# Expert products of a mixture-of-experts stage as three float32r products, with weights split on chip

## The edit

Each expert's weights come in raw; ScalarE copies them to a float32r high part, VectorE subtracts to get the low part, and the same is done to the transposed rows and activations. Every float32 product becomes three float32r products. Row `p*8 + k` of w1 and w3 now goes to partition p, so that a partition's part is one run of 8 KB in DRAM (it was 8 runs of 1 KB); the columns of the normed rows are permuted to match, and the gain ln2 is applied there, by VectorE, where ScalarE scaled them before. Raw weights have three buffers. The loop is written out 32 times. Four tiles of PLE are computed in the out-projection and stored to DRAM with half of the transposed p; the last stage loads these and w_ple again and computes the other four. The tables for overflow are computed after the loop.

```diff
-        ring = [RQKV[:, u * 6144:(u + 1) * 6144] for u in range(2)]
-        PLE_EARLY, PLE_LATE = 3, 5
+        PLE_EARLY = 4
+        def load_w13(eng, e):
+            for a, w in ((0, w1), (1, w3)):
+                eng.dma_start(w13_raw[e % 3][:, a], w[e].rearrange("(p k) n -> p k n", k=KD)).then_inc(wa_loaded[e % 3][a], 16)
+        def high_w13(act, e, a):
+            act.wait_ge(wa_loaded[e % 3][a], 16 * (e // 3) + 16)
+            act.activation(w13_hi[e % 2][:, a], w13_raw[e % 3][:, a], ACT.Copy).then_inc(s["w13_hi"], 1)
+        def low_w13(dve, e, a):
+            dve.wait_ge(s["w13_hi"], 2 * e + a + 1)
+            dve.tensor_tensor(w13_lo[e % 3][:, a], w13_raw[e % 3][:, a], w13_hi[e % 2][:, a].bitcast(fp32), ALU.subtract).then_inc(s["w13_lo"], 1)
...
 # out-projection: sync
-                sp.dma_start(tokrow[0:E, :], ...)   # now issued by ScalarE
+                sp.wait_ge(s["dpT"], 2)
+                sp.dma_start(pT_d, pT[:, 4:8, :]).then_inc(s["dple_stored"], 16)
+                for t in range(PLE_EARLY):
+                    sp.wait_ge(s["dple"], t + 1)
+                    sp.dma_start(ple_d[t], ple[:, t, :]).then_inc(s["dple_stored"], 16)
+                sp.wait_ge(s["dple_stored"], 16 * 5)
+                load_w2(sp, 2)
 # out-projection: VectorE
-                        dve.reciprocal(stat[:, 18:19], stat[:, 17:18]).then_inc(s["dh_rstd"], 1)
+                        lk(dve.reciprocal(stat[:, 18:19], stat[:, 17:18]))
+                        dve.scalar_tensor_tensor(hn[t % 2].rearrange("q (k p) -> q k p", k=KD), h[:, t, :].rearrange("q (p k) -> q k p", k=KD),
+                                                 stat[:, 18:19], ln2b.rearrange("q (p k) -> q k p", k=KD), ALU.mult, ALU.mult).then_inc(s["dhn"], 1)
                 dve.tensor_copy(to_, idf).then_inc(s["didx"], 1)
+                for a in range(2):
+                    low_w13(dve, 0, a)
+                low_w2(dve, 0)
...
 # experts: sync
+                for e in range(E):
+                    if e + 3 < E:
+                        sp.wait_ge(s["eup_psum"], e + 1)
+                        load_w13(sp, e + 3)
+                    if e >= 1 and e + 2 < E:
+                        sp.wait_ge(s["ey_psum"], e)
+                        load_w2(sp, e + 2)
 # experts: ScalarE, one step
+                    act.wait_ge(s["eup_psum"], e + 1)
+                    act.activation(act_[e % 2], PS[:, 2 + e % 2, 0:F], ACT.Silu).then_inc(s["esilu"], 1)
+                    x_high(e + 1)
+                    high13(e + 2, 0)
+                    y_out(e - 1)
+                    act.activation(actT_hi[e % 2], PS[:, 4, 0:F], ACT.Copy).then_inc(s["eactT_hi"], 1)
+                    high13(e + 2, 1)
+                    high_w2(act, e + 1)
 # experts: VectorE, one step
+                    dve.tensor_tensor(act_[e % 2], act_[e % 2], PS[:, 2 + e % 2, F:2 * F], ALU.mult).then_inc(s["eact"], 1)
+                    x_low(e + 1)
+                    low_w13(dve, e + 2, 0)
+                    dve.tensor_tensor(actT_lo[e % 2], PS[:, 4, 0:F], actT_hi[e % 2].bitcast(fp32), ALU.subtract).then_inc(s["eactT_lo"], 1)
+                    low_w13(dve, e + 2, 1)
+                    low_w2(dve, e + 1)
 # experts: TensorE
+                def three(out_, a_hi, a_lo, b_hi, b_lo, first, last):
+                    pe.matmul(out_, a_hi, b_hi, start=first, stop=False)
+                    pe.matmul(out_, a_hi, b_lo, start=False, stop=False)
+                    return pe.matmul(out_, a_lo, b_hi, start=False, stop=last)
...
 # last stage: sync and TensorE
+                sp.dma_start(wple, w_ple.rearrange("(k p) n -> p k n", p=P)).then_inc(s["fwple_loaded"], 16)
+                sp.dma_start(pT[:, 4:8, :], pT_d).then_inc(s["fpT_loaded"], 16)
                 load_y(0)
                 load_y(1)
+                for t in range(PLE_EARLY):
+                    sp.dma_start(ple[:, t, :], ple_d[t]).then_inc(s["fple_loaded"], 16)
...
+                pe.wait_ge(s["fwple_loaded"], 16)
+                pe.wait_ge(s["fpT_loaded"], 16)
-                for t in range(PLE_LATE, NT):
+                for t in range(PLE_EARLY, NT):
```

More of the change, by code:

```diff
@@ L95, in trunk_kernel @@
         y_d = dram("y_scratch", [2 * S, D])
+        ple_d = dram("ple_scratch", [4, P, D])
+        pT_d = dram("pT_scratch", [P, 4 * PLE])
         R1 = sb("R1", [P, KD * COLS])
@@ L103, in trunk_kernel @@
         RQKV = sb("RQKV", [P, 20480])
+        with nc.sbuf_tensor("R3_r", [P, 8192], fp32r) as R3_r:
+            pass
         R3 = sb("R3", [P, 8192])
@@ L1090, in trunk_kernel, with w13_at, w2_at @@
         hnT = [slot[9][:, 0:1024], slot[9][:, 1024:2048]]
-        ring = [RQKV[:, u * 6144:(u + 1) * 6144] for u in range(2)]
-        w13r = [r[:, 0:4096].rearrange("p (k a n) -> p k a n", k=KD, a=2) for r in ring]
-        w2r = [r[:, 4096:].rearrange("p (k n) -> p k n", k=2) for r in ring]
+        ln2b = slot[0][:, 1024:2048]
+        def w13_at(r, at):
+            return r[:, at:at + 4096].rearrange("p (a k n) -> p a k n", a=2, k=KD)
+        def w2_at(r, at):
+            return r[:, at:at + 2048].rearrange("p (k n) -> p k n", k=2)
+        w13_raw = [w13_at(RQKV, 2048), w13_at(RQKV, 8192), w13_at(R3, 4096)]
+        w2_raw = [w2_at(RQKV, 6144), w2_at(RQKV, 0), w2_at(R3, 0)]
+        w13_lo = [w13_at(RQKV_r, 2048), w13_at(RQKV_r, 8192), w13_at(R3_r, 4096)]
+        w2_lo = [w2_at(RQKV_r, 6144), w2_at(RQKV_r, 0), w2_at(R3_r, 0)]
+        w13_hi = [w13_at(R2_r, 0), w13_at(RQKV_r, 12288)]
+        w2_hi = [w2_at(R2_r, 4096), w2_at(RQKV_r, 16384)]
         sm2 = sb("sm2", [P, 740])
@@ L1121, in trunk_kernel @@
                   "tok_stored", "tok_loaded", "tok_tr", "idx", "gexp", "pool", "dve", "msum", "zero"), "d")
[L1123 to L1128, removed]
@@ L1130, in load_w2 @@
-        def load_w2(eng, e, u):
-            eng.dma_start(w2r[u], w2[e].rearrange("(k p) n -> p k n", p=P)).then_inc(wb_loaded[u], 16)
+        wa_loaded = [[sem("w%d_loaded%d" % (1 + 2 * a, u)) for a in range(2)] for u in range(3)]
+        wb_loaded = [sem("w2_loaded%d" % u) for u in range(3)]
+        s.update({n: sem(n) for n in ("w13_hi", "w13_lo", "w2_hi", "w2_lo")})
+        def load_w13(eng, e):
+            for a, w in ((0, w1), (1, w3)):
+                eng.dma_start(w13_raw[e % 3][:, a], w[e].rearrange("(p k) n -> p k n", k=KD)).then_inc(wa_loaded[e % 3][a], 16)
@@ L1458, in _ @@
                 pe.transpose(PS[:, 6, 0:E], tokrow[0:E, :], ident[0:E, 0:E]).then_inc(s["dtok_tr"], 1)
[L1461 to L1470, removed]
-                  "y_stored"), "e")
[L1473 to L1488, removed]
+                embed(3)
+        xg = [R1[:, 8192:9216], R1[:, 9216:10240]]
+        yb = [R3[:, 2048:3072], R3[:, 3072:4096]]
+        xT_hi = [RQKV_r[:, 18432:19456], RQKV_r[:, 19456:20480]]
+        xT_lo = [R2_r[:, 6144:7168], R2_r[:, 7168:8192]]
+        act_ = [R2[:, 8192:8448], R2[:, 8448:8704]]
+        actT_hi = [R2_r[:, 8704:8960], R2_r[:, 8960:9216]]
+        actT_lo = [R2_r[:, 9216:9472], R2_r[:, 9472:9728]]
+        tokc, tokf = R2[:, 9728:9729], R2[:, 9729:9730]
+        o_from, o_to = R2[:, 9730:9731].bitcast(u32), R2[:, 9731:9732].bitcast(u32)
+        signals("e", ("dve", "xg_loaded0", "xg_loaded1", "xT_psum", "xT_hi", "xT_lo", "up_psum", "silu", "act", "actT_psum", "actT_hi", "actT_lo", "y_psum", "y",
+                  "y_stored"), "e")
         with nc.Block() as block:
@@ L1525, in _, with x_high, y_out @@
             def _(act):
-                def y_out(e, u, i):
+                def x_high(e):
+                    act.wait_ge(s["exT_psum"], e + 1)
+                    if e >= 2:
+                        act.wait_ge(s["eup_psum"], e - 1)
+                    act.activation(xT_hi[e % 2].rearrange("p (b n) -> p b n", b=2), PS[:, 0:2, :], ACT.Copy).then_inc(s["exT_hi"], 1)
+                def y_out(e):
                     act.wait_ge(s["ey_psum"], e + 1)
-                    if ge(e, 2):
+                    if e >= 2:
@@ L1541, in ple_out @@
[L1541 to L1548, removed]
+                    act.activation(yb[e % 2].rearrange("p (b n) -> p b n", b=2), PS[:, 5:7, :], ACT.Copy).then_inc(s["ey"], 1)
@@ new lines, in high13 @@
+                def high13(e, a):
+                    if e >= 2:
+                        act.wait_ge(s["eup_psum"], e - 1)
+                    high_w13(act, e, a)
+                x_high(0)
+                high13(1, 0)
+                high13(1, 1)
+                for e in range(E):
+                    act.wait_ge(s["eup_psum"], e + 1)
+                    if e >= 2:
+                        act.wait_ge(s["eactT_psum"], e - 1)
+                    act.activation(act_[e % 2], PS[:, 2 + e % 2, 0:F], ACT.Silu).then_inc(s["esilu"], 1)
+                    if e + 1 < E:
+                        x_high(e + 1)
+                    if e + 2 < E:
+                        high13(e + 2, 0)
+                    if e >= 1:
+                        y_out(e - 1)
```

(107 more changed lines are left out.)

154 lines of the change are left out of this document (65 added, 89 removed).

## What the kernel has to compute

```python
# one layer: T = 1024 tokens, D = 1024, 32 experts of width 256, top 2 of one group, all float32
h = h + mix @ w_out
xf = rms_norm(h, ln2)
g = argmax(xf @ w_rg + b_rg); e_idx, e_w = top-2 of (xf @ w_rexp + b_rexp) within group g
for each expert e, for the tokens that chose it:
    y = (silu(x @ w1[e]) * (x @ w3[e])) @ w2[e]       # w1, w3: 1024x256, w2: 256x1024
h = h + sum of the two y of a token, weighted by e_w
h = h + sigmoid(h @ w_pg + b_pg) * (p @ w_ple)        # p: 1024x256, w_ple: 256x1024
```

## Where the time went without the edit

| | us |
|---|---|
| time, median of 3 (1203.15 to 1203.97) | 1203.48 |
| the profiled execution's span | 1198.6 |
| TensorE busy | 1092.9 (91%) |
| VectorE busy | 476.9 (40%) |
| ScalarE busy | 293.3 (24%) |
| DMA moved | 171.24 MB, mean 143 GB/s |

### Profiler output for the unedited kernel

The page is one execution under the profiler, slowest core; times in us unless marked ns, Lnnn a source line. Parts: engine busy times, 40 slices in busy tenths (PEclk is TensorE's granted clock), DMA queues, the critical chain, the costliest instruction groups (busy, mean ns, idle before and its releaser), DMA issues. The chain is left out here.

```text
span 1198.6 us, 12829 instructions
## 1 busy us (share of the span) xinstructions
PE 1092.9 (91%) x4398; PEld 683.4 (57%) x4398; DVE 476.9 (40%) x994; ACT 293.3 (24%) x602; POOL 289.4 (24%) x497
## 2 busy tenths in 40 slices
PE   8999999958998896659999889999999999968997
PEld 4455555535776775627888544444444444425885
DVE  0222222235777767653555431221211212206653
ACT  1322332233333333063332311101101111014111
POOL 0233333342749880100011212112112121100000
PEclk9999999987998998879999799999999999998999
DMA  9000000001100006335012749989899999827331
GB/s 340 23 22 22 23 22 5 5 4 19 36 1 1 1 1 151 76 104 192 36 36 71 229 135 325 317 310 331 307 317 322 320 329 328 302 71 298 113 116 53
DMA packets 118331, 171.24 MB, mean 143 GB/s; under 512 B 21395, under 2 KB 95190, under 8 KB 118262
## 3 DMA queue, kind: packets, MB, share of 16 engines
q1 hardware_dynamic: 100240, 146.24, 36.5%
q0 software_dynamic: 9776, 16.94, 3.8%
q10 hardware_dynamic: 8262, 7.39, 2.1%
HBM read 158.27 MB, written 28.45 MB: 156 GB/s over the span
## 5 line engine op out<-in xcount | busy, mean ns | idle before, releaser
L1629 PE MATMUL PS<-RQKV,R 128*128 128x512 f32 x512 | 225.2, 593 | 2.2 <-issue 1.4
L1629 PEld LDWEIGHTS PS<-RQKV,R 128*128 128x128 f32 x512 | 94.8, 190 | 109.8 <-issue 108.7
L418 PE MATMUL PS<-R 128*128 128x480 f32 x336 | 138.7, 566 | 0.0
L1619 PE MATMUL PS<-RQKV,R 128*128 128x512 f32 x256 | 115.2, 593 | 0.8 <-ACT R L1540 0.8
L1520 POOL DMA_INDIRECT y_scratch<-R,sm x32 | 32.1, 1004 | 290.0 <-DVE R L1563 290.0
L1569 DVE TENSOR_TENSOR R<-R,PS 128x256 f32<-128x256 f32 x32 | 13.5, 421 | 219.3 <-ACT R L1536 219.3
L418 PEld LDWEIGHTS PS<-R 128*128 128x128 f32 x336 | 62.8, 190 | 66.2 <-issue 66.2
L770 PE MATMUL PS<-RQKV 96*128 96x512 f32 (+3 forms) x192 | 76.0, 507 | 2.1 <-PEq L80 2.1
L795 PE MATMUL PS<-RQKV,R 128*128 128x128 f32 x576 | 76.5, 279 | 1.2 <-DVE R L746 1.2
L700 ACT ACTIVATE R<-PS,small 128x128 f32<-128x128 f32 (+7 forms) x64 | 47.4, 740 | 118.6 <-DVE small L718 104.4
L1619 PEld LDWEIGHTS PS<-RQKV,R 128*128 128x128 f32 x256 | 46.2, 190 | 47.4 <-issue 46.4
(11 more groups left out here) (357 smaller groups left out, 1726.3 us busy)
## 6 DMA issues: line engine op xcount, KB each, us to landing
RQKV<-in_w_dram SPq DMA_DIRECT2D x96, 1024.0 KB, 7.3
R<-in_x_dram SPq DMA_DIRECT2D x16, 512.0 KB, 5.4
RQKV<-y_scratch SPq DMA_DIRECT2D x15, 512.0 KB, 5.1
R<-in_w_in_dram SPq DMA_DIRECT2D x8, 720.0 KB, 11.4
R<-in_w_out_dram SPq DMA_DIRECT2D x4, 1024.0 KB, 12.5
xf_scratch<-R SPq DMA_DIRECT2D x8, 512.0 KB, 3.4
R<-in_w_pg_dram ACTq DMA_DIRECT2D x8, 512.0 KB, 13.0
out_dram<-RQKV SPq DMA_DIRECT2D x8, 512.0 KB, 2.8
```

Of the source, the lines that this page charges most:

```text
L418: last = pe.matmul(zp[c], xT[t % 2][:, k * P:(k + 1) * P], win[:, k, c * ZC:(c + 1) * ZC], start=k == 0, stop=k == KD - 1)
L1619: last = pe.matmul(PS[:, 5 + b, :], actT[u][:, k * P:(k + 1) * P], w2r[u][:, k, b * 512:(b + 1) * 512], start=k == 0, stop=k == 1)
L1629: last = pe.matmul(PS[:, 2 + u, :], xgT[u][:, k * P:(k + 1) * P], w13r[u][:, k, :, :].rearrange("p a n -> p (a n)"), start=k == 0, stop=k ...
```

## Expected

TensorE, ScalarE, VectorE and DMA were each put at 9.2 to 9.5 us an expert, with waits 9.9 us a step. 1203.5 - 48 + 13 = 1168.5 us; predicted 1168 us, 8 times in 10 between 1148 and 1188 us.

## Measured

Run time went up by 0.76%.

The changed kernel took 1210.49 us (median of 4 runs, 1209.85 to 1214.12) beside 1203.32 us for the kernel before in the same series: a ratio of 1.0076, 95% interval 1.0056 to 1.0097. The forecast was 1168 us. The profiled execution had a span of 1208.1 us, before 1198.6 us.

What follows compares the result with a forecast made beforehand.

Steps and rivals of the forecast that it cites:

- 48 us gained in the expert loop: Expert loop: each of 32 experts was to save 1.5 us, 48 us together.
- 13 us lost at its ends: Around the loop: 5 us ahead of the first expert and 8 us in the last stage were to come back.
- TensorE's need: Expert loop: 36 float32r matmuls at 8.3 us, with the transposes 9.4 us an expert, where one took 11.40 us before.
- The other engines' need: Expert loop: ScalarE's copies about 9.2 us an expert, VectorE's subtractions and two small operations about 9.3 us.
- The loop's step: Expert loop: four resources between 9.2 and 9.5 us, each waiting for another in order, so 9.9 us a step.
- time for DMA: Expert loop: 3.6 MB an expert in 8 KB runs at 381 GB/s or more, 9.5 us.
- The DMA queues were nearly full before: Expert loop of the kernel before: 317 GB/s over 11.40 us, 3.6 MB an expert, was taken as nearly full queues.
- the way to a slower kernel that I named: 8 KB runs bring no higher rate, steps stay at 11.4 us: 1217 us; slower by over 0.2% had chance 0.05.
- The handoff: Before the first expert: VectorE subtracts expert 0's weights ahead of the barrier, some 7 us, little hidden, costing 5 us.
- The last stage: Last stage: 3.7 MB more to load and TensorE's wait for w_ple before it can start, costing 8 us.
- The part that more traffic was to cost: Last stage: 3.7 MB more where DMA is already full at 381 GB/s, up to 9.7 us.
- the fifth that I had assumed: Expert loop: 8 KB runs were to raise the DMA rate from 317 GB/s to at least 381 GB/s.

## Afterwards

### Why the prediction was wrong

The forecast was 1168 us: 48 us gained in the expert loop, 13 us lost at its ends. The kernel took 1210.49 us against 1203.32 us. The main cause is that the stages around the loop lost 45 us (13.4 in the out-projection, 20.6 in the handoff to the first expert, 11.0 in the last stage), more than the 35.3 us that the loop gained. With the index load put first, the PLE stores untied from the barrier, the permutation of the rows left out and w_ple and pT not loaded again, the kernel took 1188.44 us, 0.8% less than the kernel before, with the loop within 1 us of what it was. That gives back about 22 us of the 45; the other 23 are placed in the traces, but no run removed them.

**TensorE's need was right.** 36 float32r matmuls and the transposes were put at 9.4 us an expert instead of 11.4. With half of w2 not loaded, TensorE ran without a gap at a step of 9.32 us.

**The other engines' need was near enough.** ScalarE and VectorE were put at 9.2 and 9.3 us. In that run of 9.32 us steps they were busy 86% and 92% of the time, 8.0 and 8.6 us a step, so the estimates were high, and neither set the pace.

**The loop's step was mis-sized by the time for DMA.** An expert's loads were put at 9.5 us, from 3.6 MB at 381 GB/s, and 0.4 us were allowed for the engines' waits in order: 9.9 us a step. The step was 10.4 us, and 35.3 us were gained, not 48. The 3.67 MB of an expert (three loads of 1.05 MB, and 0.53 MB of rows gathered and scattered, from 16.94 MB over 32 experts) moved at 351 GB/s in the mean. The 381 GB/s were read from a stretch of dense loads, and dense stretches of the loop reached them: in one step of the changed kernel it was 404 GB/s for 7 us, gather and scatter included. But for 3 us around each ask for the next w1 and w3 it was 202 GB/s, which the forecast did not have. That the landing of the loads sets the step is shown by taking 0.5 MB an expert away: the loop fell from 332.6 to 309.2 us. Why the rate dips around the ask stays open.

**"The DMA queues were nearly full before" was a misreading.** A busy share of 0.93 at 317 GB/s stood beside a TensorE without a gap. With w1 and w3 in runs of 1 KB in the changed kernel the queues moved 337 GB/s at a share of 0.98, and the loop took 347.9 us. So runs of 8 KB are worth 15.3 us in the loop, and the way to a slower kernel that I named, a step that stays at 11.4 us, was not what happened: even with 1 KB runs it fell to 10.9 us.

**The out-projection was missing from the sum.** It was taken as unchanged. Making the normed rows moved from ScalarE to VectorE, with reads at a stride of 8 elements: 2.23 us for 128x1024 instead of 1.29 us contiguous. A tile went from 15.1 to 17.0 us. With the permutation undone the stage took 111.0 us instead of 119.3. In another execution of the same strided code, at a granted clock of 1.00 up to 655 us instead of 0.95 in part, it took 115.9 us; so about 4.9 us are the stride's, and 3.4 us went with the lower clock. The other 5.1 us, to the 105.9 of before, stand beside TensorE's waits for VectorE's norm (5.1 us in five waits, 0.6 before), which the product now precedes in VectorE's queue; no run tested that. In the Trainium skill, "SBUF — State Buffer", section "Door 1: The DMA port swizzle", SBUF has 16-byte lines, so that float32 can be strided freely only within four elements. The trace agrees in direction: a stride of 32 bytes cost a factor of 1.74.

**The handoff was mis-sized, +20.6 us and not +5.** I saw VectorE's split of expert 0's weights and not what else the stage's end waits for. The transpose of the indices came 11.0 us later than before: from the last index store to the index load it was 8.2 us instead of 3.7, with 9 MB of weights (for three experts, and w_ple) asked for within 8 us ahead of it (3.4 us when those of experts 1 and 2 were held back), and ScalarE's in-order wait for the stores held up the PLE copies. The gather came 7.8 us later after that, behind the split and the PLE stores, and the first up product 1.8 us later still. The split ended at 721.5 us and SyncE, waiting for the stores, issued its last load at 720.0 us, so that moving one of the two alone could buy little. With the index load first, the transpose was back at 27 us, but the stores of PLE, behind the weights, then held the barrier, and the kernel was no faster (1213.87 us against 1200.54). With the split moved behind the barrier alone it was no faster either (1212.47 us). With the index load first and the stores untied from the barrier the kernel took 1202.15 us against 1198.92, and the handoff 51.0 us. The remaining 14.2 us were not taken apart by a run. That run's timeline places them: the indices were on time, the gather came 7.8 us later after them than before and 2.0 us after the end of VectorE's split, the rows took 8.8 us to reach TensorE instead of 4.5, and from there to the up product it was 1.9 us more. What the split costs once the stores are untied stays open.

**The last stage was nearly right, +11.0 us and not +8.** The 8 us were to come from 3.7 MB more in full queues and from the wait for w_ple. TensorE did wait 10.5 us for w_ple and pT before its first product, and without the two loads the stage took 122.4 us instead of 129.8. The 3.6 us that were left agree with the fourth tile of PLE, where three were done before (a tile took 3.6 us there); the forecast had no term for it. The part that more traffic was to cost, by holding w_pg up, did not show.

### What to carry to other kernels

Before a loop's gain is counted, list for every stage around it what each engine's queue must finish before the barrier, SyncE's waits for stores included, and size each piece in its new place: a removed wait is worth nothing while the next one ends at the same time. A DMA rate read in a stretch of dense loads is no mean rate for a loop: cut one step into pieces of a few microseconds and look for dips. A mean DMA busy share near 0.93 does not say that DMA sets the pace; look whether anyone waits for it. A prefetch that is asked for early delays the small transfers on the critical path that stand in the same engines.

### What the runs showed of the hardware

- An elementwise operation of VectorE on 128x1024 float32 in SBUF took 1285 ns (median) with contiguous reads and 2055 to 2339 ns with both inputs read at a stride of 8 elements.
- In the loop, loads of w1 and w3 in runs of 1 KB reached 337 GB/s at a DMA share of 0.98, those in runs of 8 KB 351 GB/s at 0.92. Run length changed the mean rate of the loop by 4%, not by the fifth that I had assumed. Plain loads in runs of 4 KB made 381 to 398 GB/s over 20 us of the last stage, and the loop with 8 KB runs 404 GB/s over 7 us of a step.
- GpSimd's issue of an indirect gather took 1.0 us (median) in the kernel before and 2.7 us in the changed one. VectorE's busy share does not explain it: with w1 and w3 in runs of 1 KB VectorE was busy 80% of the time and the median was 1.0 us. The time follows the overlap with VectorE's subtractions whose two inputs both lie in SBUF. In the changed kernel's expert stage the 7 gathers and scatters issued clear of such a subtraction took 0.97 to 1.05 us, and the 57 that overlapped one took 1.02 to 3.08 us, in the median the overlapped time and 0.9 us more. One gather issued at 896.50 us took 2.99 us beside a subtraction from 896.30 to 898.59 us. It was off the critical path here.
